# Projecting the late keys of a decoder trunk's opening between gate slabs 3 and 4, with their Silu and squares placed after the second group of gates

**Profiler page.** One profiled execution on the slowest core, in us unless ns is written; L12 is line 12 of the kernel. 1 busy time (PEld: TensorE's weight loads), 2 busy tenths in 40 slices (PEclk: granted clock), 3 DMA queues, 4 the chain that ended last, 5 costly groups with the idle time before them and its releaser, 6 DMA issues. The chain is left out here.

```text
span 2130.4 us, 32117 instructions
## 1 busy us (share of the span) xinstructions
PE 1617.8 (76%) x12821; PEld 963.6 (45%) x12821; DVE 1320.4 (62%) x2966; ACT 388.1 (18%) x725; POOL 1023.0 (48%) x1095
## 2 busy tenths in 40 slices
PE   7998889897998785599878655979876556656555
PEld 7887776764566552066655301656553001100000
DVE  4286268586554468875545677655457865776744
ACT  1332423241221012123301201322012001100001
POOL 0000030005555455665555566755555777777774
PEclk9999989997999996599999755999997555555555
DMA  9214286556999999999999999999999999999997
GB/s 251 76 50 138 101 207 196 195 176 248 342 387 406 403 401 408 370 373 399 405 404 401 398 404 378 376 405 390 404 400 405 393 391 407 406 406 403 406 407 285
DMA packets 253830, 713.61 MB, mean 335 GB/s; under 512 B 29179, under 2 KB 77782, under 8 KB 252778
## 3 DMA queue, kind: packets, MB, share of 16 engines
q0 software_dynamic: 152016, 554.47, 67.3%
q1 hardware_dynamic: 99016, 156.24, 21.1%
q10 hardware_dynamic: 2650, 0.85, 0.2%
HBM read 692.66 MB, written 18.91 MB: 334 GB/s over the span
## 5 line engine op out<-in xcount | busy, mean ns | idle before, releaser
L2577 DVE CUSTOM_DVE_ANT_0 arena<-arena,ps 128x1024 f32<-128x1024 f32 x520 | 634.6, 1220 | 519.8 <-PE ps L2641 265.0
L2478 POOL DMA_INDIRECT arena<-peer_u_dram,arena x520 | 502.9, 967 | 470.0 <-DVE arena L2577 377.8
L2525 POOL DMA_INDIRECT arena<-peer_v_dram,arena x520 | 491.0, 944 | 162.7 <-issue 151.0
L2641 PE MATMUL ps<-arena 48*128 48x512 bf16 x1040 | 261.6, 497 | 347.1 <-DVE arena L2577 334.8
L2672 PE MATMUL ps<-arena 128*32 128x512 f32 x2080 | 391.9, 837 | 35.3 <-DMA arena<-peer_v_dram,arena 35.1
L2641 PEld LDWEIGHTS ps<-arena 48*128 48x128 bf16 x1040 | 53.6, 97 | 654.9 <-DVE arena L2577 578.8
L1317 PE MATMUL ps<-arena 128*128 128x128 f32 (+1 forms) x2048 | 276.5, 293 | 26.4 <-DMA arena<-w_in_dram 13.1
L1317 PEld LDWEIGHTS ps<-arena 128*128 128x128 f32 x2048 | 255.8, 202 | 84.4 <-issue 64.3
L2621 ACT ACTIVATE arena<-arena 128x4 f32<-128x4 f32 x130 | 26.9, 207 | 916.0 <-DVE arena L2577 915.8
L1311 PE MATMUL ps<-arena 128*128 128x128 f32 (+1 forms) x1024 | 138.1, 292 | 18.5 <-DMA arena<-peer_wq_dram 8.1
L1311 PEld LDWEIGHTS ps<-arena 128*128 128x128 f32 x1024 | 127.2, 201 | 49.2 <-issue 37.6
(11 more groups left out here) (382 smaller groups left out, 1816.8 us busy)
## 6 DMA issues: line engine op xcount, KB each, us to landing
arena<-w_in_dram SPq DMA_DIRECT2D x40, 1024.0 KB, 10.6
arena<-peer_wq_dram SPq DMA_DIRECT2D x32, 1024.0 KB, 13.4
arena<-w_out_dram SPq DMA_DIRECT2D x16, 1024.0 KB, 9.3
arena<-w_in_dram SPq DMA_DIRECT2D x30, 512.0 KB, 4.0
arena<-peer_u_dram,arena POOLq DMA_INDIRECT x520
arena<-peer_v_dram,arena POOLq DMA_INDIRECT x520
arena<-w_branch_a_dram SPq DMA_DIRECT2D x8, 1024.0 KB, 9.4
arena<-w_branch_b_dram SPq DMA_DIRECT2D x8, 1024.0 KB, 9.4
```

The costliest lines, as they stand in the source:

```text
L2478: pool.indirect_dma_start(m["arena"][:, at:at + D], None, m["a"]["peer_u"][0], offsets(m, k)).then_inc(m["sem"](f"e_u{k % RU // UB}"), 16)
L2525: pool.indirect_dma_start(e["V"][j % RV], None, a["peer_v"][0], offsets(m, j)).then_inc(v_in[j % RV // BATCH], 16)
L2577: dve.tensor_tensor_reduce(u, u, ps[:, 0:2, :], 1.0, 0.0, ALU.mult, ALU.add, e["hp"][:, c:c + 1]).then_inc(sem("e_h"), 1)
L2641: mm = pe.matmul(ps[:, h, :], e["pick"][r, i:i + 1].to_broadcast([3 * GROUP, P]), e["xp"][r, g % 2, :], start=True, stop=True)
```

**Starting point.**

| quantity | before |
|---|---|
| median of 3 runs | 2135.64 us |
| profiled execution, its own time / span | 2132.81 / 2130.4 us |
| PE busy | 1617.8 us (76%) |
| DVE busy | 1320.4 us (62%) |
| ACT busy | 388.1 us (18%) |
| POOL busy | 1023.0 us (48%) |
| mean DMA rate over the span | 335 GB/s |

**Computes.**

```python
def time_mix(h, shift_prev, wkv0, conv_buf, ssm0, lp, chunked):
    p = h @ lp['w_in']
    ...
    gates = jax.nn.sigmoid(p[..., RW_COLS + GD_COLS:])
    ya, shift_new, wkv = rwkv_branch(p_rw, shift_prev, wkv0, lp)      # o -> group norm, + bonus, * g
    yb, conv_new, ssm = gdn_branch(p_gd, conv_buf, ssm0, lp, chunked) # q, k, v: causal conv of 4 taps, silu, l2norm
    ya = ya.astype(h.dtype) @ lp['w_branch_a']
    yb = yb.astype(h.dtype) @ lp['w_branch_b']
    merged = gates[..., :D_MODEL] * ya + gates[..., D_MODEL:] * yb
    return merged @ lp['w_out'], (shift_new, wkv, conv_new, ssm)

def decoder_layer(x, shift_prev, wkv0, conv_buf, ssm0, lp, chunked):
    mix, st = time_mix(x, shift_prev, wkv0, conv_buf, ssm0, lp, chunked)
    x1 = layer_norm(DN_ALPHA * x + mix, lp['ln1_g'], lp['ln1_b'])
    ff = peer_ffn(x1, lp['peer_wq'], lp['peer_subkeys'], lp['peer_u'], lp['peer_v'])
    x2 = layer_norm(DN_ALPHA * x1 + ff, lp['ln2_g'], lp['ln2_b'])
    return x2, st
```

**Patch.** The keys move from place 50.6 to 42.7, between slabs 3 and 4, in the numbers and in `SEQUENCE`. The threshold of `later` falls from 50.5 to 42.7, so all of the front with numbers from 42.7 to 50.5 is shifted by 9: slabs 4 to 7, the second group of gates, and the RWKV output norm `orw` at 43.2. The first slab of keys is now among the five that are loaded ahead, so `late_pe` reads it from its place used once. ScalarE's Silu and squares of the keys get number 62.0 (of the queries, unchanged). VectorE's convolution of the keys moves with the keys, to 46.95, 49.2, 51.45 and 53.7.

```diff
 def later(at):
 
-    return at + (0.0 if at < 50.5 else 9.0 if at < 54.4 else 18.0)
+    return at + (0.0 if at < 42.7 else 9.0 if at < 54.4 else 18.0)
...
 LATE = "kqzv"
-LATE_AT = dict(k=50.6, q=63.4, v=107.0, z=123.7)
+LATE_AT = dict(k=42.7, q=63.4, v=107.0, z=123.7)
...
-SEQUENCE = [("f", i) for i in range(8)] + [("k", 0), ("k", 1), ("f", 8), ("f", 9), ("q", 0), ("q", 1)] + [("f", i) for i in range(10, 16)] + [
+SEQUENCE = [("f", i) for i in range(4)] + [("k", 0), ("k", 1)] + [("f", i) for i in range(4, 10)] + [("q", 0), ("q", 1)] + [("f", i) for i in range(10, 16)] + [
     ("keys", 0)] + [("f", i) for i in range(16, NSLAB)] + [("v", 0), ("v", 1), ("z", 0), ("z", 1)]
...
                 number = slab_number(0, h, g)
+                once, arrival, arrived_at = slab_place(m, number)
+                weights = ring[number % SLOTS] if once is None else once
                 if ct == 0:
-                    _, arrival, arrived_at = slab_place(m, number)
                     pe.wait_ge(arrival, arrived_at)
                 if h == 0:
                     free(g, ct)
                 for k in range(4):
-                    mm = pe.matmul(ps[:, bank(g, ct), 0:NL_], ring[number % SLOTS][:, k, ct * P:(ct + 1) * P], m["xT"][:, 4 * h + k, P:NP],
+                    mm = pe.matmul(ps[:, bank(g, ct), 0:NL_], weights[:, k, ct * P:(ct + 1) * P], m["xT"][:, 4 * h + k, P:NP],
                                    start=(h == 0 and k == 0), stop=(h == 1 and k == 3))
...
     def squares(g, c):
         conv = lb["conv"][g]
-        yield late_at(g, 4) + 2.4
+        yield max(late_at(g, 4) + 2.4, begins(0) + 62.0)
         act.wait_ge(sem("b_conv"), 4 * c)
```

**Estimate beforehand.** TensorE and VectorE were taken to set the pace in turn, without slack after the norm. Queries 5.3 us late, 8.4 with a slow clock, were taken as 6.5 us for the kernel: 2142 us, range 2136.5 to 2147.

**Effect.** About level: a run takes 0.36% more time than it did.

| quantity | before | after |
|---|---|---|
| median of 21 runs of each | 2133.12 us (2126.51 to 2140.05) | 2141.68 us (2130.86 to 2148.78) |
| ratio after / before | | 1.0036, 95% interval 1.0025 to 1.0048 |
| profiled execution's span | 2130.4 us | 2136.2 us |
| PE / DVE busy over the span | 1617.8 / 1320.4 us | 1618.7 / 1320.2 us |
| first matmul of the long stretch | 504.88 us | 513.25 us |

A forecast was written before the change was run, and what follows sets the result against it.

The forecast's parts named there:

- The gain on TensorE: TensorE, keys: the 6.91 us wait for their first weights and 3.1 us of slow clock both go, 10 us.
- The norm lost the hole: VectorE: the 6.6 us norm, formerly run before the sample's rows landed, now follows 40.6 us of work, done at 335.8.
- TensorE's wait and the clock: TensorE before slab 8: free by about 318, waits some 17 us for the norm; 3.1 us more if the clock falls.
- 5.3 to 8.4: Start of the queries on TensorE: 5.3 us late, or 8.4 if the clock falls in the longer wait.
- the delay reaches the end unchanged: After slabs 8 and 9: sample states' second half, queries and merge have no slack, so the delay should reach the end.
- the 6.5 us: Whole kernel: the delay taken, with the queries' start forecast 5.3 us late, or 8.4 with a fallen clock.

**Why the prediction was right.**

**The cause.** The change made the kernel slower because it pushed the RWKV output norm on VectorE behind other work, and not because it moved the keys. With the norm alone put back in its old place and the keys left in the new one, the kernel took 2127.46 us, ratio 0.9958 (0.9941 to 0.9975) to the kernel before. With the norm alone put late and the keys left in the old place it took 2143.96 us, ratio 1.0037 (1.0022 to 1.0052), as much as the whole change (1.0036, 1.0025 to 1.0048). In the changed kernel slab 8, the first slab that needs the norm, starts at 334.70 us, 0.1 us after the norm's end; with the norm back in place it starts at 317.60.

**The gain on TensorE was real.** It was forecast that the wait of 6.91 us for the key weights and the slow first matmuls of the keys (23.88 against 20.81 us) would both go, 10 us together. They did: the keys took 20.81 us right behind slab 3 at full clock. With the norm back in place the queries started at 327.91 against 338.18 us before, 10.3 us earlier. With the norm late the same move of the keys is worth only 3.8 us (344.69 against 348.44 with the norm alone late), because VectorE then decides when slab 8 starts; what is left are two waits of VectorE for ScalarE, of 1.16 and 2.48 us, that are not there with the keys early.

**The norm lost the hole that it had lived in.** The forecast had VectorE idle until the sample's rows land at about 288.6, then 40.6 us of sample states and convolutions and 6.6 us of norm, done at 335.8. Measured: the rows landed at 287.2 after 20.44 us of idle time, and the norm ended at 334.6. The 6.6 us of norm had been nearly free while they were spent in that idle time (with the norm there the sample states start at 289.25 and not at 287.24, 2.0 us later); behind it they lengthen a queue that slab 8 waits for. What hurts is not the 6.6 us alone, but that slab 8 had depended on an operation finished 39 us ahead of it (290.3 against 328.9), and now stands behind all that VectorE has queued up to the norm.

**TensorE's wait and the clock.** Forecast: gate slabs done at about 318, a wait of some 17 us, and up to 3.1 us more if the clock fell. Measured: done at 316.3, a wait of 18.39 us, the granted clock at 0.50 for the next 4.8 us, and 9.94 us for two slabs that take 7.7 at full clock, 2.3 us lost. The granted clock rose from 0.50 to 1.00 within the two slabs. The Trainium skill, "TensorE: Matmul & The Clock Gate", section "What's actually happening", has two levels, 1.2 and 2.4 GHz, with the lower one as the state of an idle engine; the trace agrees, with 0.50 after the wait and 1.00 through the queries.

**The carry to the end: one term was small.** The queries start 6.5 us later (344.69 against 338.18), inside the forecast 5.3 to 8.4, and the forecast took 6.5 for the whole kernel. The opening ends 8.4 us later, and the medians of 21 runs differ by 8.6 us. The term that was mis-sized is that the delay reaches the end unchanged: it grew by 1.9 us on the way. Three stretches of matmuls account for it, each behind a wait of TensorE that is the same in both kernels. Slab 12, behind 1.87 us, took 3.81 us before and 5.44 after (granted clock 0.56 at its start). The 16 matmuls of LayerNorm sums (L1334), behind 2.05 and 2.04 us, took 2.05 and 3.65 (granted clock 0.50, then 0.58). The first 64 matmuls of the expert queries (L1311), behind 1.98 us, took 8.76 before (granted clock 0.64 in their first 4 us) and 7.38 after. That is 1.6 + 1.6 - 1.4 = 1.8 us. It is a matter of how the clock fell in one profiled execution of each kernel, and the prediction had no term for it. That the opening's 8.4 us and the medians' 8.6 agree so well is partly chance: with the norm alone put late the opening ended 12.1 us later in the profiled execution, and the medians were 8.4 us apart (4.7 to 11.1).

**The absolute time was met partly by luck.** 2142 us was forecast and 2141.68 measured, but the base taken was 2135.64 us (3 runs) and the longer series put the kernel before at 2133.12. The forecast difference was 6.4 us; the measured one was 8.6. Inside the sum, too, two errors offset each other in part: the norm ended 1.2 us earlier than taken, and the slow clock behind the long wait cost 2.3 us, where the 6.5 us left room for 1.2.

**The later Silu helped.** With Silu and squares of the keys put back ahead of the gates on ScalarE, slab 8 started at 338.86 us and not at 334.70, as the sigmoids that free its PSUM banks then stood behind ScalarE's wait of 25.82 us for the convolution. The kernel's time, 2146.18 us and ratio 1.0048 (1.0031 to 1.0064), does not tell it from the changed one.

**What to carry to other kernels.**

A static order kept by numbers and a threshold moves everything that lies between: list for each engine what crosses which wait, and not only what the change was meant to move. Small work that runs while its engine waits for data can be nearly free, as this norm was; behind that wait it is added to the queue, and whoever needs its result waits for the queue. With only the norm's number kept, the same change gained 8 us where it had cost 9.

**What was not expected of the hardware.**

The same wait on TensorE, 1.87 us ahead of slab 12, was followed by matmuls at full clock in one kernel (32 in 3.81 us) and at half clock in another (5.44 us). Timeline of the kernel before, 297 to 420 us:

```profile
370.80 3.81 PE L1317 MATMUL ps<-arena 128*128 128x128 f32 x32 [1.87 <-DVE arena L1524]
...
393.39 2.05 PE L1334 MATMUL ps<-arena 128*128 128x128 f32 x16 [2.05 <-ACT arena L1439]
...
400.50 8.76 PE L1311 MATMUL ps<-arena 128*128 128x128 f32 x64 [1.98 <-issue]
```

and of the kernel after, 345 to 460 us:

```profile
377.32 5.44 PE L1317 MATMUL ps<-arena 128*128 128x128 f32 x32 [1.87 <-DVE arena L1524]
...
401.54 3.65 PE L1334 MATMUL ps<-arena 128*128 128x128 f32 x16 [2.04 <-ACT arena L1439]
...
410.24 7.38 PE L1311 MATMUL ps<-arena 128*128 128x128 f32 x64 [1.98 <-issue]
```

The third pair goes the other way: 8.76 us before and 7.38 after, behind the same 1.98 us. So a wait of about 2 us was sometimes followed by 1.4 to 1.6 us more of slow matmuls and sometimes by none. Slab 12 ran in 3.81 us in two further kernels (the norm put back; Silu put back) and in 5.44 with the norm alone put late, behind 1.81 to 1.86 us. Two such waits that fall badly come to some 3 us, an estimate from these rows, as much as a third of what this change cost. What decides it was not tried here, nor whether one kernel falls the same way in each of its executions: each has one trace.
